# Moving the spare-expert round from fifth to seventh place in a mixture-of-experts stage

## The edit

The list that orders the rounds is altered, and with it the two places in GpSimd's program at which the spare weights are asked for. `PAIRS` (8) stands for the spare round.

```diff
-ORDER = [0, 1, 2, 3, PAIRS, 4, 5, 6, 7]
+ORDER = [0, 1, 2, 3, 4, 5, PAIRS, 6, 7]
...
                 for o in range(ROUNDS - 1):
                     store(o)
                     if o + 4 < ROUNDS:
                         fetch(o + 4)
-                    if o == 1:
+                    if o == 3:
                         spare_weights(0)
                         spare_weights(1)
-                    if o == 3:
+                    if o == 5:
                         spare_weights(2)
```

## The computation

```python
hid = jax.nn.silu(jnp.einsum("td,edf->tef", x, wg)) * jnp.einsum("td,edf->tef", x, wu)
hid = hid * combine[..., None].astype(hid.dtype)
y = jnp.einsum("tef,efd->td", hid, wd)
```

## The kernel as it stood

| | before |
|---|---|
| median of 3 runs | 1549.44 us (1542.33 to 1552.08) |
| the profiled execution | 1542.33 us, span 1540.0 us |
| PE busy | 1261.8 us (82%) |
| queue q1 (regular weights), share of 16 engines | 331.37 MB, 55.1% |
| queue q0 (spare weights, token rows) | 85.90 MB, 14.7% |
| chain that ended last | PE 66%, DMA 17%, DVE 6%, issue 5% |
| PE waiting for spare downs | 66.1 us in 4 waits |
| PE waiting for spare ups | 15.9 us in 2 waits |

### Profiler output for the unedited kernel

How to read it: one execution, slowest core, us unless ns; L and a number is a source line. 1 busy time by engine, 2 the same in 40 slices (tenths; PEclk the granted TensorE clock), 3 DMA queues, 4 the chain that set the end, 5 groups by cost and what they waited for, 6 DMA issues and landing times.

```text
span 1540.0 us, 22820 instructions
## 1 busy us (share of the span) xinstructions
PE 1261.8 (82%) x9738; PEld 724.6 (47%) x9738; DVE 363.4 (24%) x1127; ACT 304.4 (20%) x672; POOL 165.1 (11%) x231
## 2 busy tenths in 40 slices
PE   4889948799998999759798897889985767698595
PEld 2445324358865556324475433355532326463244
DVE  1442101420035134001211123213400014621013
ACT  1231101411135231101222112213110113311013
POOL 3001210100000001311100000000131020013110
PEclk8899979899999999988899998889997787899798
DMA  8999989932268658897922257515899795179882
GB/s 326 421 421 419 392 349 408 358 121 87 104 227 292 273 205 345 353 408 309 391 110 70 76 204 284 223 55 205 331 372 396 319 399 213 42 292 345 345 352 82
DMA packets 93265, 420.59 MB, mean 273 GB/s; under 512 B 12691, under 2 KB 38791, under 8 KB 52072
## 3 DMA queue, kind: packets, MB, share of 16 engines
q1 hardware_dynamic: 68048, 331.37, 55.1%
q0 software_dynamic: 24112, 85.90, 14.7%
q10 hardware_dynamic: 1000, 1.80, 0.3%
HBM read 418.93 MB, written 25.86 MB: 289 GB/s over the span
## 4 chain that ended last, share of the span: by engine, by line
PE 66%; DMA 17%; DVE 6%; issue 5%; POOL 3%; ACT 2%; SPq 1%; POOLq 0%; ACTq 0%; DVEq 0%
PE bank L423 62%; DMA sb_ring<-in_w_exp_down,sb_spare 6%; DMA sb_ring<-in_w_exp_up,sb_spare 3%; DMA sb_arena<-slot_out,sb_slots 2%; DMA sb_ring<-in_w_ada 2%; DMA slot_out<-sb_arena,sb_homes 2%; PE bank L868 2%; POOL sb_ring L1963 2%; DMA slot_out<-sb_arena 1%; DMA sb_arena<-in_k_band 1%; POOL sb_arena L1984 1%; DMA sb_arena<-token_rows,sb_rows 1%; SPq L410 1%; PE bank L800 1%; PE bank L886 1%
## 5 line engine op out<-in xcount | busy, mean ns | idle before, releaser
L423 PE MATMUL bank<-sb_ring,sb_arena 128*32 128x256 f32 (+1 forms) x5792 | 454.8, 441 | 124.2 <-DMA sb_ring<-in_w_exp_down,sb_spare 66.1
L423 PEld LDWEIGHTS bank<-sb_ring,sb_arena 128*32 128x32 f32 x5792 | 209.1, 113 | 338.0 <-issue 177.5
L423 PE MATMUL bank<-sb_ring,sb_hT 128*128 128x256 f32 x528 | 116.4, 383 | 2.6 <-ACT sb_hT L1087 2.6
L423 PE MATMUL bank<-sb_arena 128*128 128x128 f32 (+8 forms) x600 | 108.3, 331 | 9.7 <-DVE sb_arena L1726 5.9
L423 PE MATMUL bank<-sb_ring,sb_cond 128*2 128x512 f32 x768 | 105.2, 678 | 12.7 <-DMA sb_ring<-in_w_ada 11.9
L423 PEld LDWEIGHTS bank<-sb_ring,sb_hT 128*128 128x128 f32 x528 | 101.2, 192 | 17.8 <-issue 3.2
L423 PEld LDWEIGHTS bank<-sb_arena 128*128 128x128 f32 (+1 forms) x600 | 84.1, 199 | 36.1 <-issue 8.9
L423 PE MATMUL bank<-sb_arena,sb_ring 128*128 128x384 f32 (+2 forms) x288 | 95.0, 507 | 0.9 <-ACT sb_arena L1141 0.9
L1790 DVE TENSOR_TENSOR sb_arena<-sb_arena,bank 128x256 f32<-128x256 f32 x36 | 15.2, 421 | 313.6 <-PE bank L423 313.6
L423 PE MATMUL bank<-sb_hT,sb_ring 128*128 128x384 f32 x256 | 85.4, 497 | 0.7 <-DVE sb_hT L1608 0.7
L1797 DVE COPY sb_arena<-bank 128x512 f32<-128x512 f32 x36 | 24.9, 692 | 197.8 <-PE bank L423 197.8
(11 more groups left out here) (304 smaller groups left out, 1154.2 us busy)
## 6 DMA issues: line engine op xcount, KB each, us to landing
sb_ring<-in_w_ada SPq DMA_DIRECT2D x96, 1024.0 KB
sb_ring<-in_w_exp_gate SPq DMA_DIRECT2D x64, 1024.0 KB
sb_ring<-in_w_exp_up SPq DMA_DIRECT2D x64, 1024.0 KB
sb_ring<-in_w_exp_down SPq DMA_DIRECT2D x64, 1024.0 KB
sb_ring<-in_w_mlstm_in SPq DMA_DIRECT2D x12, 1024.0 KB
token_rows<-sb_arena POOLq DMA_DIRECT2D x12, 512.0 KB, 4.0
slot_out<-sb_arena POOLq DMA_DIRECT2D x8, 512.0 KB, 9.8
sb_ring<-in_w_mlstm_out SPq DMA_DIRECT2D x4, 1024.0 KB
```

The lines of the kernel that those rows point to most:

```text
L423: return pe.matmul(out, lhsT, rhs, start=first, stop=last)
```

## Measured

Change in run time: +1.0%.

| | before | after |
|---|---|---|
| median of 17 runs each, paired on the same chips | 1543.72 us | 1560.83 us |
| ratio, 95% interval | 1 | 1.0103 (1.0084 to 1.0124) |
| span of the profiled execution | 1540.0 us | 1558.6 us |
| DMA moved | 420.59 MB | 420.59 MB |
| PE busy | 1261.8 us | 1258.2 us |

A forecast was written before the change was run, and what follows sets the result against it. Weight transfers were taken to bound the expert stage: some 17.5 us a regular round against TensorE's 12.01 us. Sum: 1549 + 32 - 12 - 8 = 1561 us; predicted 1560 us, between 1533 and 1584 us.

The forecast's parts named there:

- the gather: Gather of the rows after the last down rounds: fewer weights outstanding, so 4 us gained in three layers, 12 us.
- idle transfers used: Expert stage: some of the idle transfer share of 0.10 in 30 us is used, some 2 us a layer, 8 us.
- Two rounds ahead of the spare round: Expert stage: two moved regular rounds cost 32 us ahead, 24 us leave behind; 8 us more in each of four layers.
- The spare fetch keeps its distance: Spare round: fetches keep their distance, so waits stay (layer 1: ups 5.00 us, downs 16.83 us); fetches start against a backlog.
- The way to the other side: Ahead of the spare round: full ring carries six rounds at 12.01 us, nothing lost, 20 us given back, some 1529 us.
- the stock of twelve: Expert stage: ring of twelve units, full when the rounds begin, hides transfers' excess over TensorE's time for some four rounds.

## Looking back

### Why the prediction came out, and which step failed

The prediction gave 1560 us, between 1533 and 1584 us; the kernel takes 1560.83 us, 1.03% more than before (0.84% to 1.24%), at the border of two of the prediction's cases, within 1% (chance 0.42) and slower by over 1% (0.38). That the times agree within 1 us is luck. Its base was 1549.44 us, and the base measured beside after is 1543.72 us; the loss was predicted as 12 us and is 17 us. Nor did its terms come out one by one. The traces of the two kernels, whose spans differ by 18.6 us, give for the four layers together:

| stretch of the expert stage | predicted | measured |
|---|---|---|
| first gates to spare downs | +128 us (4 x 32) | +136.6 us |
| spare downs to the end of the last downs | -96 us (4 x 24) | -111.6 us |
| from there to the gather of the rows | 0 us | +3.3 us |
| the gather | -12 us | -11.0 us |
| idle transfers used | -8 us | no gain found |
| sum | +12 us | +17.3 us |

*Cause.* The main cause is the sixth regular round, the second of the two that the change puts ahead of the spare round. With only one of the two moved the kernel took 0.9964 of the time before (1537.6 us), with both 1.0103. In layers 1 to 3 the first moved round sets back the spare downs by 10 to 13 us, about TensorE's own 12 us; the second by 18 to 22 us and takes only 11 to 13 us away behind the spare round. With half of that one round's weights left out, 12.6 MB of 420.59 MB, the kernel took 1508.96 us, 52 us less than after, while 25.2 MB left out of the first two rounds brought 36 us. It matters where the bytes stand: in layer 1 the transfers run at 414 to 419 GB/s from the fourth round until the spare weights are there.

*Two rounds ahead of the spare round, predicted 32 us a layer, against 24 us that leave behind it.* Right in kind: the rounds cost more ahead than behind. Both sizes were too small. The spare downs start 38.6, 32.5, 34.0 and 31.5 us later in layers 0 to 3, and 28.0, 28.7, 27.3 and 27.6 us leave behind them, so 25.0 us are lost on balance where 32 were forecast. The even spread over layers and rounds was wrong: layer 0, which starts its rounds at 416 GB/s, gives 10.6 us of the 25.0, and with the new order in layer 0 alone that layer took 9.2 us longer to the end of its gather. The 32 us were called the middle between 24 and 35 us; the middle is 29.5 us, and with it the sum would have been 1551 us. Behind the spare round TensorE was taken to run at 12.01 us a round. Before, the last round still waited for its weights there, in layer 1

```profile
734.28 3.66 PE L423 MATMUL bank<-sb_ring,sb_arena 128*32 128x256 f32 x64 [1.18 <-DMA sb_ring<-in_w_exp_up]
...
741.08 5.34 PE L423 MATMUL bank<-sb_ring,sb_arena 128*32 128x512 f32 x32 [2.09 <-DMA sb_ring<-in_w_exp_down]
```

and in after it does not. These 3.3 us are most of the 4.7 us by which layer 1 gave back more than 24 us; the prediction had them at nothing.

*The spare fetch keeps its distance, so both waits stay, but it meets a backlog.* The backlog is right; that both waits stay is not. The wait for the spare downs stayed (66.1 and 64.6 us), the wait for the spare ups went from 15.9 to 41.7 us. In layer 1 the last transfer of the spare ups stands in the chains, from its issue to its landing, before, with one round moved and in after, as

```profile
636.95 18.66 DMA sb_ring<-in_w_exp_up,sb_spare
```

```profile
657.54 15.84 DMA sb_ring<-in_w_exp_up,sb_spare
```

```profile
676.92 26.93 DMA sb_ring<-in_w_exp_up,sb_spare
```

Counted from the first gates it is issued 12.4 us later with the first moved round and another 14.2 us later with the second, and with the second it takes 11.1 us longer to land. In layer 0 the second round delays the issue by 18.5 us and the landing takes 1.1 us longer: there the lag is ahead of the issue. How the transfer gets slower in layer 1 the prediction did not see. In before the regular queue moved nothing from 40 to 55 us after the first gates, and most of the spare weights came in that time, at 413 and 424 GB/s in its last two slices of 5 us (from the packets of the trace). In after the regular queue still moved 21 and 59 GB/s at its slowest, between 70 and 80 us, and from 80 us on the rest of the spare weights came at 184 GB/s beside its 239 GB/s. The Trainium skill says, under "Queues, rings and completion order" of the page "DMA: Bandwidth & Descriptors", that each engine takes turns between the queues that have work; the trace agrees, with 215 and 216 GB/s side by side in one slice of the spare downs of before.

*The gather, predicted 4 us in three layers.* Right in sum, 11.0 us against 12, by compensation: layer 0 won 0.2 us, layer 1 3.2, layer 2 8.5, and layer 3 lost 0.8.

*Idle transfers used, predicted 8 us.* This step failed. Ahead of the spare round the idle share did go, from 0.10 in a stretch of 30 us to nothing (a share of 1.02 from 635 to 674 us). But it came back behind it: in layer 1 the last stretch, 32 us, has a share of 0.77, and in layer 3 the windows behind the spare downs show, before and in after,

```profile
1457.00:1486.00 29.00, 29.00 (x408) 14.84 (x404) 4.57 (x8) 4.80 (x10) 4.17 (x5) 1.00 0.99 402
```

```profile
1500.00:1528.00 28.00, 25.34 (x242) 10.57 (x243) 4.88 (x6) 5.42 (x8) 8.02 (x8) 0.92 0.33 112
```

so 0.33 where it was 0.99 (and 0.62 in the 24 us behind that). Little is left to load when the spare downs arrive, and TensorE still has 22 us of work. From the first gates to the end of the gather the shares are 0.98, 0.92, 0.91 and 0.88 in layers 0 to 3 before and 0.95, 0.91, 0.92 and 0.85 in after; times the lengths, the idle time of the transfers grew from about 51 to about 62 us instead of being used. Without the 8 us the predicted loss is 20 us, but that this is near the 17 us measured is luck too, as the other terms missed by up to 15.6 us and cancel in part.

*The way to the other side, the full ring carries all six rounds.* It carries five in layers 1 to 3, and there it does turn the time: 1537.6 us with one round moved. The prediction treated the two rounds as one lump, between 24 and 35 us; the edge ran between them. The time that it gave for this way, 1529 us, lay outside its own range.

*Open.* The 36 us from halving the first two rounds are more than the stock of twelve explains; by the traces 12.7 us are in layer 0, 12.4 us in layer 2, which loads one spare set less there, and 4.7 and 3.7 us in layers 1 and 3, which were not traced further. Nor was it traced what makes up the rest of what left behind the spare downs, and the 3.3 us between the last downs and the gather.

### What to carry to other kernels

A work item whose data cannot be loaded ahead is a point at which the ring refills. In this kernel it stood best where the stock of the ring is just used up: later, the rounds ahead of it ran at the pace of the transfers, which then stood partly idle behind it. Count the stock, plus what the transfers bring per round, against what a round uses, and try the neighbouring places, as one step here was a gain and two a loss. Compare the transfer share ahead of and behind the point: here 1.02 ahead and 0.77 behind went with the place that was too late.

### What the runs showed of the hardware

The wait for the spare downs depends strongly on the regular loads beside them: in the old order, with half the weights of the two rounds behind the spare round left out, it fell from 66.1 to 26.4 us over four layers, and in layer 1, with the same spare weights, from 16.83 to 5.26 us. Two queues with work on the same engines got about the same rate (215 and 216 GB/s in one slice of 5 us), although TensorE waited for one of them only. The Trainium skill gives a ceiling of 435 GB/s for the sixteen engines ("DMA: Bandwidth & Descriptors", "Where 436 GB/s comes from"); the highest slices of the page show 421 GB/s, before and after.

The granted clock of TensorE was on average 0.75 and 0.77 of 2.4 GHz, so in part at its lower level of 1.2 GHz, in the two stretches of layer 1 of after with the long waits (674 to 742 us), and 1.00 in the two before them. The 64 matmuls of the spare ups took 6.29 us behind a wait of 10.83 us there, and 3.66 us behind one of 1.26 us in the same order with half the weights of the two moved rounds left out: the long wait cost 2.6 us more than its own length.
